# Scattering expert rows in turned form, with a turned sum, and a place of its own for one conditioning block

### Which function is being tuned?

```python
def adaln(cond, w, b):
    return (jax.nn.silu(cond) @ w + b).reshape(cond.shape[0], N_MOD, D_MODEL)

def hier_moe(h, w_gr, b_gr, w_er, b_er, w_gate, w_up, w_down):
    ...   # top-1 group, top-2 experts of it, their weights in combine
    hg = jnp.einsum('td,edf->tef', t, w_gate)
    hu = jnp.einsum('td,edf->tef', t, w_up)
    act = jax.nn.silu(hg) * hu * combine[:, :, None].astype(t.dtype)
    return jnp.einsum('tef,efd->td', act, w_down).reshape(h.shape)

# in the trunk, per layer and stream: h = h + gate * sub_layer(modulate(rmsnorm(h), ...))
```

### Which lines change?

For pairs 2 to 6 (x = 1 to 5, `TURNED_PAIRS`) the scatter is made with TensorE transposes of 128 x 128 blocks against a one-hot matrix, 16 per pair, so that its result has channels on partitions and tokens along the row. Pair 1 does it with 16 matmuls of the same shape. The results of pairs 1 to 6 are added in four turned sums; before the last pairs the sums are turned back with 16 transposes (`folded`) and added to `hid`. Pairs 7 and 8 are scattered as before. The gate and the expert weight are now multiplied in on VectorE ahead of the scatter (`y_gated`, in place of the ScalarE copy of the down product and of the multiplication after the scatter). The expert weights of the slots come from two matmuls of two columns each. In the loads, `A0.2.0` gets a place of its own (`EARLY`), and the first layer issues `G0.0` ahead of `U1.0`.

```diff
+TURNED_PAIRS = range(1, LAST - 1)
...
-        first = ["U1.0", "G0.0", "G0.1", "U0.0", "U0.1", "U1.1", "G1.1", "G1.0"]
+        first = ["G0.0", "U1.0", "G0.1", "U0.0", "U0.1", "U1.1", "G1.1", "G1.0"]
...
+            elif w == "A0.2.0":
+                b = EARLY
...
+                    cols = slice(r * ROUND_COLS, (r + 1) * ROUND_COLS)
+                    if ROOM[k] == EARLY:
+                        for c in range(2):
+                            sp.dma_start(slot_rows(k)[c], rows[:, 2 * q + c, cols]).then_inc(full[EARLY], 16)
...
                     for s in range(S):
-                        last = nc.tensor.transpose(bank(3, S, P)[:, s, :], onehot_w[:, s, :], mat("ident"))
+                        turned = onehot if x in TURNED_PAIRS else onehot_w
+                        last = nc.tensor.transpose(ps[3][:, s * P:(s + 1) * P], turned[:, s, :], mat("ident"))
+                    if x in TURNED_PAIRS:
+                        for s in range(S):
+                            last = nc.tensor.matmul(ps[3][:, T + 2 * s:T + 2 * s + 2], onehot[:, s, :], perm[:, 6, s, x:x + 2],
+                                                    start=True, stop=True)
...
                         if h and between is not None:
                             act_transposes(between)
+                        if h and between == LAST:
+                            folded()
...
+                    for h in range(2):
+                        dst = bank(row_bank(x, 2 * s + h), 4, P)
+                        for c in range(4):
+                            rows = y_rows[s][:, (4 * h + c) * P:(4 * h + c + 1) * P]
+                            to = ghT[:, x % 2, s * P:(s + 1) * P]
+                            if x:
+                                last = nc.tensor.transpose(dst[:, c, :], rows, to)
+                            else:
+                                last = nc.tensor.matmul(dst[:, c, :], rows, to, start=True, stop=True)
+                        last.then_inc(out_mm, 1)
+
+                def folded():
+
+                    pe.wait_ge(out_added, 4 * (LAST * (n + 1) - 1))
+                    pe.wait_ge(xg_ev, 2 * PAIRS * (n + 1))
+                    pe.wait_ge(xg_merged, MERGES * (n + 1))
+                    for i in range(4):
+                        for c in range(4):
+                            last = nc.tensor.transpose(bank(fold_bank(i), 4, P)[:, c, :], sums[i][:, c * P:(c + 1) * P], mat("ident"))
+                        last.then_inc(fold_mm, 1)
...
-                        scatter(x - 1)
+                        scatter(x - 1, 0)
+                        if x < LAST:
+                            gather(x + 1, 1, [0])
+                        scatter(x - 1, 1)
+                        if x < LAST:
+                            gather(x + 1, 1, [1])
...
+                def y_gated(x):
+
+                    dve.wait_ge(slot_done, AT[n, f"D{x}.1"] + 1)
+                    dve.wait_ge(gt_ev, PAIRS * n + x + 1)
+                    rows = psum[:, 6:8, :].rearrange("p j n -> p (j n)")
+                    for s in range(S):
+                        if x in TURNED_PAIRS:
+                            w = T + 2 * s
+                            last = V.scalar_tensor_tensor(y_rows[s], rows, ghT[:, x % 2, w:w + 1], gate[:, 1, s, :], ALU.mult, ALU.mult)
+                        else:
+                            last = V.tensor_tensor(y_rows[s], rows, gate[:, 1, s, :], ALU.mult)
+                        last.then_inc(y_ev, 1)
+
+                def add_folded():
+
+                    for i in range(4):
+                        s, j = divmod(i, 2)
+                        dve.wait_ge(fold_mm, 4 * n + i + 1)
+                        cols = slice(j * 512, (j + 1) * 512)
+                        V.tensor_tensor(hid[:, s, cols], hid[:, s, cols], ps[fold_bank(i)][:, :], ALU.add).then_inc(fold_added, 1)
```

More of the change, by code:

```diff
@@ L120 @@
 GATED, TURNS, ROOMS = RING + 2, RING + 3, RING + 4
+EARLY = ROOMS
 def places():
     room, before, use = [None] * len(LOADS), [None] * len(LOADS), [0] * len(LOADS)
-    last, uses = {}, [0] * ROOMS
+    last, uses = {}, [0] * (ROOMS + 1)
     for n in range(DEPTH):
@@ L147 @@
 FIRST_IN = {(b, n): min((i for i, k in enumerate(ISSUE) if ROOM[k] == b and LOADS[k][0] == n), default=None)
-            for b in range(RING, ROOMS) for n in range(DEPTH)}
+            for b in range(RING, ROOMS + 1) for n in range(DEPTH)}
 VECS = [("g1", DEPTH * DC), ("g2", DEPTH * DC), ("ada_b", DEPTH * NMOD * DC), ("cond", DC * S),
@@ L228, in build @@
         onehot_w = carve(1280, S, P)
-        ghT = carve(1536, 3, T)
+        ghT = carve(1536, 2, T + 8)
         ysb = carve(2304, 1, D)
-        ygated = [ysb, carve(4352, 1, D)]
+        y_rows = [ysb[:, 0, :], outtmp[:, :, :].rearrange("p j n -> p (j n)")]
         sgl = carve(3328, 1, FF)
@@ L235, in build @@
         squares = [carve(10240, 1, D), carve(4352, 1, D)]
-        vactT = adarow[:, :].rearrange("p (c n) -> p c n", c=FF // P)
+        vactT = carve(1024, FF // P, P)
+        sums = [mats[:, MAT_AT["dft_c"]:MAT_AT["seq_ns"] + 1, :].rearrange("p m n -> p (m n)"), gaterow[:, :], adarow[:, :],
+                dtw_flat[:, 512:1024]]
         finalg = carve(0, 1, D)
@@ L321, in slot_rows @@
         def slot_rows(k):
-            return rooms[ROOM[k]].rearrange("p (c n) -> p c n", c=2)
+            if ROOM[k] == EARLY:
+                return [acc[:, :, :].rearrange("p s n -> p (s n)"), arena[:, 5376:7424]]
+            return [rooms[ROOM[k]][:, c * 2048:(c + 1) * 2048] for c in range(2)]
         def slot_half(k, c, h):
@@ L333, in slot_half @@
             return half.rearrange("p (c n) -> p c n", c=c)
-        full = [sem(f"ring_full{i}") for i in range(ROOMS)]
+        full = [sem(f"ring_full{i}") for i in range(ROOMS + 1)]
         slot_done = sem("slot_done")
@@ L362, in build @@
         out_scaled, out_added = sem("out_scaled"), sem("out_added")
+        last_mm, fold_mm, fold_added = sem("last_mm"), sem("fold_mm"), sem("fold_added")
         v_go, v_w, v_gu, v_sg, v_act = sem("v_go"), sem("v_w"), sem("v_gu"), sem("v_sg"), sem("v_act")
@@ L400, in row_bank, with fold_bank @@
         def row_bank(x, i):
-            return {LAST - 1: (4, 5, 0, 1), LAST: (2, 3, 4, 5)}.get(x, (6, 7, 1, 2))[i]
+            return {LAST - 1: (4, 5, 0, 1), LAST: (2, 3, 4, 5)}.get(x, (1, 2, 6, 7))[i]
+        def fold_bank(i):
+            return (0, 1, 4, 5)[i]
         def block_of(w, rows0, cols):
@@ L473, in _ @@
                     rows = a["ada_w"][la].rearrange("(c p) n -> p c n", p=P)
-                    load(k, slot_rows(k), rows[:, 2 * q:2 * q + 2, r * ROUND_COLS:(r + 1) * ROUND_COLS])
+                    cols = slice(r * ROUND_COLS, (r + 1) * ROUND_COLS)
+                    if ROOM[k] == EARLY:
+                        for c in range(2):
+                            sp.dma_start(slot_rows(k)[c], rows[:, 2 * q + c, cols]).then_inc(full[EARLY], 16)
+                    else:
+                        load(k, rooms[ROOM[k]].rearrange("p (c n) -> p c n", c=2), rows[:, 2 * q:2 * q + 2, cols])
                 else:
@@ L636, in arrive @@
             def arrive(k):
-                pe.wait_ge(full[ROOM[k]], (32 if ROOM[k] in (GATED, TURNS) else 16) * (USE[k] + 1))
+                pe.wait_ge(full[ROOM[k]], (32 if ROOM[k] in (GATED, TURNS, EARLY) else 16) * (USE[k] + 1))
             def dense_chan(k, m, dst, src=at, nk=DC):
@@ L756, in ada_slot @@
                         last = nc.tensor.matmul(ps[7][32 * g:32 * g + 32, :], condp[:, 2 * q + c, :],
-                                                slot_rows(k)[:, c, g * SLOT_COLS:(g + 1) * SLOT_COLS],
+                                                slot_rows(k)[c][:, g * SLOT_COLS:(g + 1) * SLOT_COLS],
                                                 start=(q == 0 and c == 0), stop=False)
@@ L1172, in gather_first, with gather @@
                     turned_weights(0)
-                def gather(x, t):
+                def gather(x, t, streams=range(S)):
                     pe.wait_ge(onehot_ready, PAIRS * n + x + 1)
-                    for s in range(S):
+                    for s in streams:
                         if s:
@@ L1187, in gather @@
                         last.then_inc(xg_mm, 1)
-                    if t:
+                    if t and S - 1 in streams:
                         turned_weights(x)
@@ L1222, in up_product @@
                     if x >= 2:
-                        pe.wait_ge(out_scaled, 4 * (PAIRS * n + x - 2) + 3)
+                        pe.wait_ge(out_added, 4 * (LAST * n + x - 2) + 1)
                     pair_rows(x, "U", 1)
@@ L1229, in act_transposes @@
                     if x >= 2:
-                        pe.wait_ge(out_scaled, 4 * (PAIRS * n + x - 2) + 4)
+                        pe.wait_ge(out_added, 4 * (LAST * n + x - 2) + 2)
                     for c in range(FF // P):
@@ L1236, in down_product @@
                     pe.wait_ge(actT_ev, PAIRS * n + x + 1)
-                    pe.wait_ge(y_ev, LAST * n + x)
```

(87 more changed lines are left out.)

### What does the profiler show before the change?

One profiled execution on the slowest core, in us unless ns is written; L12 is line 12 of the kernel. 1 busy time (PEld: TensorE's weight loads), 2 busy tenths in 40 slices (PEclk: granted clock), 3 DMA queues, 4 the chain that ended last, 5 costly groups with the idle time before them and its releaser, 6 DMA issues.

```text
span 1752.0 us, 20206 instructions
## 1 busy us (share of the span) xinstructions
PE 1665.5 (95%) x8226; PEld 834.8 (48%) x8226; DVE 605.4 (35%) x1327; ACT 369.8 (21%) x744; POOL 99.2 (6%) x156
## 2 busy tenths in 40 slices
PE   5999999899999999999999999999999999999997
PEld 3443433367544333334774433435787554433332
DVE  1142323300533233130066332314233895422333
ACT  2131111110332111021201211103232662311111
POOL 0000000000000000000000000000000871000000
PEclk9999999999999999999999999999999999999999
DMA  9999999987859999998746999999874584899995
GB/s 389 397 421 425 424 425 424 416 324 283 325 200 426 425 423 424 424 369 342 282 149 257 426 424 424 424 424 376 320 266 145 152 280 165 306 410 424 425 424 234
DMA packets 103825, 614.06 MB, mean 350 GB/s; under 512 B 8144, under 2 KB 8416, under 8 KB 52400
## 3 DMA queue, kind: packets, MB, share of 16 engines
q1 hardware_dynamic: 97072, 586.78, 82.6%
q0 software_dynamic: 6656, 25.91, 4.7%
HBM read 608.34 MB, written 4.33 MB: 350 GB/s over the span
## 4 chain that ended last, share of the span: by engine, by line
PE 74%; DMA 13%; DVE 7%; ACT 4%; issue 2%; SPq 0%; POOL 0%; DVEq 0%; ACTq 0%; POOLq 0%
PE psum L1209 22%; PE psum L643 13%; PE psum L650 10%; PE psum L1254 10%; DMA ring<-in_moe_w_up 7%; PE psum L1279 5%; PE psum L756 3%; DMA ring<-in_ada_w 3%; PE psum L681 3%; DMA arena<-in_moe_w_up 2%; ACT arena L1631 1%; PE psum L1186 1%; DVE arena L2127 1%; ACT arena L1579 1%; PE psum L1232 1%
## 5 line engine op out<-in xcount | busy, mean ns | idle before, releaser
L1209 PE MATMUL psum<-ring,arena 128*64 128x512 f32 x1152 | 255.1, 597 | 8.8 <-DMA ring<-in_moe_w_up 8.8
L643 PE MATMUL psum<-at,ring 128*128 128x256 f32 x1024 | 225.3, 382 | 3.4 <-ACT at L1417 3.4
L643 PEld LDWEIGHTS psum<-at,ring 128*128 128x128 f32 x1024 | 194.9, 191 | 31.5 <-ACT at L1417 3.5
L650 PE MATMUL psum<-ring,at 128*128 128x512 f32 (+1 forms) x416 | 172.3, 569 | 3.6 <-ACT at L1417 3.2
L2188 DVE TENSOR_TENSOR arena<-arena,psum 128x512 f32<-128x512 f32 x32 | 34.0, 1063 | 372.4 <-PE psum L1209 372.4
L1209 PEld LDWEIGHTS psum<-ring,arena 128*64 128x64 f32 x1152 | 83.2, 137 | 165.7 <-issue 165.7
L1209 PE MATMUL psum<-arena 128*64 128x512 f32 x512 | 144.4, 598 | 7.0 <-DMA acc<-in_moe_w_up 6.1
L1279 PE MATMUL psum<-arena 128*128 128x512 f32 x256 | 118.3, 605 | 10.5 <-ACT arena L1631 4.5
L650 PEld LDWEIGHTS psum<-ring,at 128*128 128x128 f32 x416 | 75.2, 190 | 87.8 <-issue 83.5
L1254 PE MATMUL psum<-arena 128*64 128x512 f32 x448 | 115.3, 595 | 0.0
L1970 DVE COPY_PREDICATED arena<-of_late,psum 128x512 f32<-128x512 int32 x56 | 40.8, 729 | 196.7 <-ACT arena L1624 195.1
(11 more groups left out here) (328 smaller groups left out, 1886.8 us busy)
## 6 DMA issues: line engine op xcount, KB each, us to landing
ring<-in_ada_w SPq DMA_DIRECT2D x48, 2048.0 KB, 13.3
ring<-in_moe_w_gate SPq DMA_DIRECT2D x40, 2048.0 KB, 24.5
ring<-in_moe_w_up SPq DMA_DIRECT2D x32, 2048.0 KB, 20.9
ring<-in_moe_w_down SPq DMA_DIRECT2D x24, 2048.0 KB, 23.0
arena<-in_moe_w_down SPq DMA_DIRECT2D x24, 2048.0 KB, 27.6
arena<-in_moe_w_up SPq DMA_DIRECT2D x16, 2048.0 KB, 19.2
ring<-in_ssd_w_in SPq DMA_DIRECT2D x12, 2048.0 KB, 11.0
arena<-in_moe_w_gate SPq DMA_DIRECT2D x8, 2048.0 KB, 26.7
```

The costliest lines, as they stand in the source:

```text
L643: last = nc.tensor.matmul(dst, slot(k)[:, c, m * P:(m + 1) * P], src[:, c, :], start=(c == 0), stop=(c == nk - 1))
L650: last = nc.tensor.matmul(dst, src[:, c0 + c, s * P:(s + 1) * P], slot(k)[:, wc0 + c, 0:cols], start=(start and c == 0), stop=(stop and c ...
L1209: last = nc.tensor.matmul(ps[b][e * CAP:(e + 1) * CAP, :], rows, block_rows[:, c, :], start=(h == 0 and c == 0), stop=(h == 1 and c == 3))
```

### How long did it take before?

| | us |
|---|---|
| time, median of 3 runs | 1762.89 (1758.8 to 1763.78) |
| profiled execution, its own time | 1753.75 |
| profiled execution, span | 1752.0 |
| PE busy | 1665.5 (95%) |
| DVE busy | 605.4 (35%) |
| ACT busy | 369.8 (21%) |
| DMA, mean rate | 350 GB/s, 614.06 MB |
| chain that ended last | PE 74%, DMA 13%, DVE 7% |

### What happened to the run time?

Change in run time: +0.93%.

| | before | after |
|---|---|---|
| time, median | 1762.71 us (1758.8 to 1763.78, 4 runs) | 1777.22 us (1774.69 to 1778.9, 4 runs) |
| ratio | 1 | 1.0093, 95% interval 1.0075 to 1.0111 |
| profiled execution, its own time | 1753.75 | 1776.34 |
| profiled execution, span | 1752.0 | 1774.3 |
| PE busy | 1665.5 (95%) | 1660.7 (94%) |

By the ratio the change makes the kernel slower by 0.93%, some 16 us; the two medians of the table are 14.5 us apart.

A forecast was written before the change was run, and what follows sets the result against it. It took DMA weight loading to bound work ahead of each last up product, TensorE work behind it. 1762.9 + 6.3 (fold) - 2 (place) = 1767, rounded down to 1766 us for possible layer 4 savings; range 1755 to 1773.

The forecast's parts named there:

- the term for what stands behind the last wait: Between the halves of the seventh down product: 16 added transposes, 2.1 us, paid in layers 2 to 4, +6.3 us.
- another 1 us a layer at worst: End of each layer: new order of gating, fold and scatter makes TensorE wait; with no gain from the new place, 1772 us.
- TensorE's saving ahead of the last up product is lost in waits for weights: Five pairs a layer: about 1.2 us saved each, 24 us in all, expected back as waits since DMA is full.
- The place of its own for the conditioning block gives 2 us: Layer 1, 44 to 88 us, DMA share 0.95: the new place fills DMA holes, -2 us.
- The fold costs 2.1 us in each of layers 2 to 4: Seventh down product: 16 transposes paid in layers 2 to 4, +6.3 us; in layer 1 later-landing conditioning blocks hide them.

### Why was the prediction wrong?

The forecast was 1766 us, between 1755 and 1773 us, most likely within 0.3% of the kernel before; measured were 1777.22 us, 0.93% slower.

**The main cause lies behind the last wait for weights of layers 2 to 4. In the traced execution 10.9 us were lost there because the fold and a slower TensorE clock stand behind that wait, and 7.9 us because TensorE stood idle before or in the last down product, beside a load of instructions, and worked slower behind it; by the traces this hangs on where the code lies, which the change moved.** In timed runs, moving the fold ahead of the last wait brought the ratio from 1.0093 to 1.0059 (some 6 us); shifting the code in addition, with 29 small matmuls near the start, brought it to 1.002 (0.9998 to 1.0043; some 7 us). And the kernel before, with its code merely shifted by 46 tiny matmuls, took 1776.68 us, 0.93% more than unshifted. The split is only as sharp as the intervals, which just touch at each step. The shift by itself is less sure: the changed kernel with its fold left in place and its code shifted lost both gaps in its trace, but its timed ratio stayed at 1.0101 (1.0064 to 1.0139).

**The step that failed is the term for what stands behind the last wait.** The forecast put it at 2.1 us in each of layers 2 to 4, 6.3 us in all, and at another 1 us a layer at worst. Against a second trace of the kernel before it measured 10.1 us in layer 2, 5.1 in layer 3 and 3.6 in layer 4, together 18.9 us.

Point by point:

- *TensorE's saving ahead of the last up product is lost in waits for weights.* Right. A pair of the turned scatter takes 26.32 us (188.91 to 215.23) instead of 27.40, 1.08 us less as forecast (1.2), but from the first gather of layer 4 to its last up product it took 193.28 us, before 192.64. TensorE's idle time on up weights rose from 15.9 to 27.8 us. TensorE was busy 4.8 us less, and the mixture of layer 4 was not shorter for it.
- *The place of its own for the conditioning block gives 2 us.* Right in layer 1: the DMA share from 60 to 80 us rose from 0.95 to 1.01 and the last up product started 2.8 us earlier. The forecast took the share of 0.95 for the whole stretch from 44 to 88 us, where its row covered 60 to 80 us. Alone the place gave 0.9991 (0.9978 to 1.0004), so at the end of the kernel it isn't clear of nothing.
- *The fold costs 2.1 us in each of layers 2 to 4.* Right in size: 1.75 us, and 0.2 us more of waiting for the gating (1.23 us in front of the scatter on VectorE, 1.02 before on ScalarE). In layer 1 it was to be hidden, and nearly was: from the last up product to the first ScalarE work of layer 2's conditioning it took 44.73 us, before 44.31.
- *Missing: the clock behind the last wait.* The sum treated waits on weights as free, for they ended when the weights landed. But behind waits of 2.42, 2.66 and 2.71 us in layers 2, 3 and 4 the granted clock fell to 0.50 of full (735 to 737, 1185 to 1187 and 1732 to 1734 us), and the last up product took 8.78 instead of 7.09 us, 5.1 us in all. With the fold's transposes in the wait, the products took 7.02 to 7.09 us. The length of the wait doesn't decide it alone: in layer 1 of the same trace the product behind a wait of 2.72 us took 7.09 us at a clock of 1.00, in the changed kernel with shifted code the one behind 2.70 us in layer 2 took 7.09 us, and in the second trace of the kernel before one behind 2.04 us took 8.80 us. So part of these 5.1 us is chance of the one traced execution. What else decides it isn't shown.
- *Missing: the supply of instructions, which no term of the sum had.* In layer 2 TensorE stood idle for 4.85 us in front of the last down product, and that product then took 8.63 instead of 7.04 us, together 6.4 us; in layer 3 the last down product was interrupted for 1.3 us and took 1.5 us longer. In layer 2 the queue q8 loaded nothing from 730 to 756 us, and one packet of 16 KB during the gap. In layer 3 such a packet began between 1208 and 1208.5 us and took 1.0 us, and the interruption ran from 1209.5 to 1210.8 us. The gap vanished in the trace when the same kernel was shifted by 96 instructions, and one of 3.4 us appeared at this place when the kernel before was shifted. So it is a matter of code place, which the change altered: by the traces it has 400 more matmul passes in the whole, each with a load of weights, and as counted in the two built programs its TensorE code is 220 instructions longer in each layer. By what rule the place decides isn't shown; the author's estimate, from where the last down product lies in the built programs, behind the branch over the code for overfull experts, named layer 2 rightly for both kernels, but for the shifted kernel before it wanted a gap in layer 3, where none was, and it left layer 4 open, where one of 1.6 us was. That the branch plays a part was not shown.

The second trace of the kernel before had a span of 1758.1 us, 16.2 us less than the changed kernel's. They add up as follows: the changed kernel is 4.4 us ahead at the last up product of layer 2 (733.65 against 738.09; 1.7 us of it is a slow product in layer 1 of the second trace), loses 18.9 us behind the last waits of layers 2 to 4 (three times 1.75 us of fold, 0.2 of gating and 1.69 of clock, and 7.9 us of the gaps and the slower work behind them), and another 1.8 us in small differences in between and at the end.

What stays open: why the timed runs of the shifted kernels spread by 15 us (1767.13 to 1782.97, 1767.25 to 1781.89, 1757.24 to 1772.47), where the kernel before spreads by 9. Gaps that open only in some executions would explain it; no trace of a slow one exists.

### What carries over to other kernels?

Here work saved ahead of a wait for a full DMA was worth nothing, and work put behind the last such wait was paid in full. The same 16 transposes cost about 2 us behind the wait and next to nothing in it (the last up product of layer 2 started at 733.07 us with them ahead of it, 733.65 with them behind it), and the product behind them ran at the full clock in layers 2 to 4 (1.00, 7.02 to 7.09 us; behind the wait alone 0.50 for a time, 8.78 us). This kernel had a term that no row of the kernel before shows, 7.9 us of gaps and slower work behind them: look in the trace for idle time of TensorE that nothing releases (here 4.85 us) beside a load of instructions. Shifting its code with 46 tiny matmuls made the kernel before 0.93% slower, so before a change of less than 1% is blamed or praised, run it once more with the code shifted.

### What did the hardware show unexpectedly?

- 46 matmuls whose results nobody uses, which kept TensorE busy for 5.0 us near the start, made the kernel before 16 us slower (ratio 1.0093, 1.0062 to 1.0124). The gaps in its trace, and the slower work behind one of them, make 6.5 us of it.
- TensorE stood idle for 3.4 to 5.0 us in front of the last down product of layer 2 around a load of 16 KB of instructions that itself took 1.1 us in the changed kernel, where the DMA share was 1.04 from 757 to 759 us and 0.97 from 759 to 761 us.
- Waits of 2.42 to 2.71 us were followed by a product of 8.78 us, with the granted clock at 0.50 for a time, and one of 2.72 us in the same execution by 7.09 us at 1.00.
- The kernel before varies between 1753 and 1763 us, and its mean granted clock with it (0.994 at 1753.07, 0.986 at 1762.98 us). Which up products ran slow differs between its two traces: the first of layer 2 in one (8.61 us), the last up product of layer 1 and an earlier one of layer 2 in the other (8.80 and 8.79 us).
